# Output-weight remainders split between GpSimd and VectorE, and a plain barrier ahead of attention, in a two-layer encoder

## The edit

- Phase A's end: GpSimd signalled the barrier with a one-column memset (`sign`) and waited for its stores to land behind the barrier; now it waits for them first and then takes the barrier as the other engines do. SyncE loaded two of phase B's parameters (`sinkAll`, `rotQ`) ahead of the barrier, and its waits for the stores stood behind it, in front of the loads that needed them; now all ten parameter loads stand behind the barrier, without waits of their own.
- Phase C's output weights: VectorE subtracted all eight remainders; now it takes blocks 3, 5 and 7, and GpSimd takes 0, 1, 2, 4 and 6, in a row. VectorE's block 7 stands ahead of `bias(1)`. ScalarE rounded two blocks ahead of the first unit's transposed probabilities and four behind its output; now it rounds six there. TensorE waits for each block on the engine that made it.

```diff
--- before.py
+++ after.py
@@ -92,6 +92,8 @@
 TURN_GROUPS = 3 * NB + 1
 TAIL = 2 * BANK
 QT = P + META
+W_OUT_DVE = (3, 5, 7)
+W_OUT_POOL = (0, 1, 2, 4, 6)
 W_OUT_GROUP = (0, 0, 0, 1, 1, 1, 2, 2)
 
 X_GROUPS = ((0, 1, 2), (3, 4, 5), (6, 7), (8, 9))
@@ -292,7 +294,6 @@
         ident = m("ident", [P, P])
         half = m("half", [P, 1])
         lateK = m("lateK", [P, 16])
-        sign = m("sign", [P, 1])
         ln1T = m("ln1T", [P, 2, KD])
         stats = [m(f"stats{i}", [P, 12]) for i in range(2)]
         mv = [m(f"mv{i}", [P, 2]) for i in range(2)]
@@ -960,22 +961,12 @@
                         load_split(sp, l, "B", slice(0, 2))
                     if t >= 6:
                         load_split(sp, l, "B", slice(t - 4, t - 3))
-
-                sp.wait_ge(S("a_z"), 3 * TILES * (l + 1))
-                sp.dma_start(*small_loads(l, "B")[0]).then_inc(S("params_in"), 16)
-                sp.dma_start(*small_loads(l, "B")[1]).then_inc(S("params_in"), 16)
                 barrier(sp, phase_no(l, "A"))
 
-
-                sp.wait_ge(S("vs_out"), 16 * (9 * (l + 1)))
-                for dst, src in small_loads(l, "B")[2:]:
-                    sp.dma_start(dst, src).then_inc(S("params_in"), 16)
-                sp.wait_ge(S("sqT_out"), 16 * (TILES * (l + 1)))
+                load_params(sp, l, "B")
                 for t in range(2):
                     for dst, src in band_loads(t):
                         sp.dma_start(dst, src).then_inc(S(f"b_band_in{t % 2}"), 16)
-                sp.wait_ge(S("cqT_out"), 16 * (4 * (l + 1)))
-                sp.wait_ge(S("kv_out"), 16 * (3 * TILES * (l + 1)))
                 for i in range(2):
                     r = rows(8 + i)
                     for a in range(2):
@@ -1223,15 +1214,12 @@
                 if l == 0:
                     for i in range(2):
                         pool.wait_ge(S(f"yo_out{i}"), 16 * (TILES // 2))
-
-                pool.memset(sign[:, :], 0.0).then_inc(S("phase_done"), 1)
-                pool.wait_ge(S("phase_done"), 5 * phase_no(l, "A"))
-
-
                 pool.wait_ge(S("cqT_out"), 16 * (4 * (l + 1)))
                 pool.wait_ge(S("sqT_out"), 16 * (TILES * (l + 1)))
                 pool.wait_ge(S("vs_out"), 16 * (9 * (l + 1)))
                 pool.wait_ge(S("kv_out"), 16 * (3 * TILES * (l + 1)))
+                barrier(pool, phase_no(l, "A"))
+
                 for s in range(2):
                     pool.memset(mxc[s][:, :, :, :], 3e38)
                     pool.memset(f(SA[s][:, :, :]), 0.0)
@@ -1284,6 +1272,11 @@
                     dst = MIX[r0:r0 + NS, 512:1024].rearrange("t (h d) -> h t d", d=HD)
                     pool.dma_start(dst, mixs[n % 2][:, :]).then_inc(S(f"mixs_out{n % 2}"), 16)
 
+                def w_out_lo(k):
+                    pool.wait_ge(S("wo_hi"), KD * l + k + 1)
+                    pool.tensor_tensor(woutl[:, k, :], woraw[:, k, :], f(wouth[:, k, :]), ALU.subtract)\
+                        .then_inc(S("wo_lo"), 1)
+
                 def mix_root(s):
                     r = rows(row_tile(s))
                     pool.wait_ge(S("c_mse"), A(l, s) + 1)
@@ -1295,6 +1288,8 @@
 
                 keys_lo(0)
                 mix_root(0)
+                for k in W_OUT_POOL:
+                    w_out_lo(k)
                 for n in range(1, UNITS):
                     if n >= 2:
 
@@ -1684,12 +1679,10 @@
                 mix_sq(0)
                 params(act, (l, "E"))
                 soft(0)
-                for k in range(2):
-                    w_out_hi(k)
                 turned_hi(0)
                 mix_hi(0)
                 out_hi(0)
-                for k in range(2, 6):
+                for k in range(6):
                     w_out_hi(k)
                 for n in range(1, UNITS):
                     if n >= 2:
@@ -2268,26 +2261,22 @@
                 bias(0)
                 mix_norm(0)
                 inverse(0)
-                w_out_lo(0)
                 turned_lo(0)
                 mix_lo(0)
                 out_lo(0)
-                for k in range(1, 5):
-                    w_out_lo(k)
+                w_out_lo(W_OUT_DVE[0])
+                w_out_lo(W_OUT_DVE[1])
                 for n in range(1, UNITS):
                     if n >= 2:
                         mix_lo(n - 1)
+                    if n == 1:
+                        w_out_lo(W_OUT_DVE[2])
                     bias(n)
-                    if n == 1:
-                        w_out_lo(5)
                     if n >= 2:
                         out_lo(n - 1)
                     if n == 3:
                         rotary_lo(1)
                     inverse(n)
-                    if n == 1:
-                        w_out_lo(6)
-                        w_out_lo(7)
                     turned_lo(n)
                     mix_eps(n)
                     mix_norm(n)
@@ -2826,7 +2815,10 @@
                             pe.wait_ge(S("c_res"), A(l, s))
                     for k in range(k0, k1):
                         if s == 0:
-                            pe.wait_ge(S("wo_rest"), KD * l + k + 1)
+                            if k in W_OUT_DVE:
+                                pe.wait_ge(S("wo_rest"), len(W_OUT_DVE) * l + W_OUT_DVE.index(k) + 1)
+                            else:
+                                pe.wait_ge(S("wo_lo"), len(W_OUT_POOL) * l + W_OUT_POOL.index(k) + 1)
                         for c0 in (0, 512):
                             ins = three(YB[0:r, c0:c0 + 512], hi[:, k, 0:r], lo[:, k, 0:r],
                                         wouth[:, k, c0:c0 + 512], woutl[:, k, c0:c0 + 512], k == 0, k == KD - 1)
```

## What the kernel has to compute

```python
z = jnp.einsum('btd,de->bte', h, w_in)
cq, ckv, kr, sq, sk, sv = jnp.split(z, IN_SPLITS, axis=-1)
# two groups of heads over the chunk-causal prompt, and over each stream's cache
...
o_a = jnp.einsum('bthl,lhv->bthv', o_lat, w_uv).reshape(b, t, MLA_OUT)
mix = jnp.concatenate([rms_norm(o_a, g_a), rms_norm(o_swa, g_b)], axis=-1)
x = layer_norm(ALPHA * x + jnp.einsum('btm,md->btd', mix, w_out), ln1_g, ln1_b)
hid = jax.nn.silu(jnp.einsum('btd,df->btf', x, wg)) * jnp.einsum('btd,df->btf', x, wu)
return layer_norm(ALPHA * x + jnp.einsum('btf,fd->btd', hid, wd), ln2_g, ln2_b)
```

## Where the time went without the edit

| what | value |
| --- | --- |
| median of 3 runs | 3329.88 us (3323.12 to 3336.93) |
| the profiled execution's own time | 3323.12 us |
| its span in the trace | 3320.8 us |
| TensorE (PE) busy | 3074.2 us, 93% |
| VectorE (DVE) busy | 1526.8 us, 46% |
| ScalarE (ACT) busy | 869.8 us, 26% |
| GpSimd (POOL) busy | 832.9 us, 25% |
| mean granted TensorE clock | 0.959 of full speed |

### Its profile

The page is one execution under the profiler, slowest core; times in us unless marked ns, Lnnn a source line. Parts: engine busy times, 40 slices in busy tenths (PEclk is TensorE's granted clock), DMA queues, the critical chain, the costliest instruction groups (busy, mean ns, idle before and its releaser), DMA issues. The chain is left out here.

```text
span 3320.8 us, 46210 instructions
## 1 busy us (share of the span) xinstructions
PE 3074.2 (93%) x18240; PEld 2791.8 (84%) x18240; DVE 1526.8 (46%) x2883; ACT 869.8 (26%) x1678; POOL 832.9 (25%) x680
## 2 busy tenths in 40 slices
PE   7968888998999999999879788889999999999997
PEld 6956666877999999999879566668789999999996
DVE  6757777653222222222544677776532222222225
ACT  3333334435111111111223233344441111111111
POOL 2323333431212121111422233334212121111113
PEclk9989998999999999999989898989999999999998
DMA  4321104533111111110222211055331111111101
GB/s 161 129 78 34 33 23 153 167 124 110 45 38 42 40 44 38 38 38 25 109 97 98 69 33 33 23 159 178 110 110 42 41 43 39 38 38 38 38 25 71
DMA packets 129041, 231.68 MB, mean 70 GB/s; under 512 B 37744, under 2 KB 78960, under 8 KB 128592
## 3 DMA queue, kind: packets, MB, share of 16 engines
q1 hardware_dynamic: 118336, 198.80, 18.3%
q0 software_dynamic: 10576, 31.14, 2.4%
HBM read 175.46 MB, written 50.38 MB: 68 GB/s over the span
## 5 line engine op out<-in xcount | busy, mean ns | idle before, releaser
L2403 PE MATMUL PS<-xh,fwh 128*128 128x390 f32 (+1 forms) x2112 | 718.8, 340 | 2.0 <-DVE fwl L2309 1.4
L2404 PE MATMUL PS<-xl,fwh 128*128 128x390 f32 (+1 forms) x2112 | 720.0, 341 | 0.0
L2405 PE MATMUL PS<-xh,fwl 128*128 128x390 f32 (+1 forms) x2112 | 718.9, 340 | 0.0
L2351 DVE TENSOR_TENSOR acc<-acc,PS 128x390 f32<-128x390 f32 (+1 forms) x432 | 241.9, 560 | 420.6 <-PE PS L2405 420.6
L2329 DVE TENSOR_TENSOR gate<-PS,gate 128x390 f32<-128x390 f32 x132 | 74.4, 564 | 738.2 <-PE PS L2405 736.9
L2403 PEld LDWEIGHTS PS<-xh,fwh 128*128 128x128 f32 x2112 | 397.9, 188 | 5.1 <-DVE xl L2249 2.6
L2404 PEld LDWEIGHTS PS<-xl,fwh 128*128 128x128 f32 x2112 | 397.3, 188 | 0.4
L2405 PEld LDWEIGHTS PS<-xh,fwl 128*128 128x128 f32 x2112 | 397.3, 188 | 0.0
L2403 PE MATMUL PS<-hidh,fwh 128*128 128x390 f32 (+1 forms) x1056 | 359.5, 340 | 5.2 <-DVE hidl L2333 4.5
L2405 PE MATMUL PS<-hidh,fwl 128*128 128x390 f32 (+1 forms) x1056 | 360.8, 342 | 0.0
L2404 PE MATMUL PS<-hidl,fwh 128*128 128x390 f32 (+1 forms) x1056 | 359.4, 340 | 0.0
(11 more groups left out here) (441 smaller groups left out, 5421.1 us busy)
## 6 DMA issues: line engine op xcount, KB each, us to landing
raw<-in_W_FF SPq DMA_DIRECT2D x88, 512.0 KB, 3.2
fraw<-in_W_FF SPq DMA_DIRECT2D x44, 512.0 KB, 3.2
sqt_scratch<-sqTs POOLq DMA_DIRECT2D x18, 512.0 KB, 4.2
hc<-out_H SPq DMA_DIRECT2D x18, 512.0 KB, 3.5
out_H<-yo POOLq DMA_DIRECT2D x18, 512.0 KB, 3.0
dkraw<-in_CKVT SPq DMA_DIRECT2D x16, 520.0 KB, 4.5
QS<-sqt_scratch SPq DMA_DIRECT2D x16, 512.0 KB, 3.4
mt<-mix_scratch SPq DMA_DIRECT2D x16, 512.0 KB, 4.6
```

The source lines that it names most:

```text
L2351: dve.tensor_tensor(a, a, Tb[e % 2][:, 0:NT[i]], ALU.add).then_inc(S("f_y"), 1)
L2403: pe.matmul(out, wh, mh, start=start, stop=False)
L2404: pe.matmul(out, wh, ml, start=False, stop=False)
L2405: return pe.matmul(out, wl, mh, start=False, stop=stop)
```

## Expected

Between the two touched joints of each layer the kernel was taken as bound by TensorE or the attention chain, so delays pass to the end. 2 x 2.5 (entry) + 2 x 3 (output weights) = 11 us gave 3341 us, range 3327 to 3356.

## Timing with the edit

New time over old: 1.0065, so slower.

The changed kernel took 3354.29 us (median of 4 runs, 3350.40 to 3356.41) against 3329.78 us for the kernel before in the same comparison: 24.5 us longer, a ratio of 1.0065 with a 95% interval from 1.0044 to 1.0086. It is slower, by well under 1%. Seventeen further executions of the changed kernel had a median of 3350.66 us (3340.44 to 3362.12).

The account below looks back on a forecast made before the run.

Parts of the forecast that it names:

- The landing wait: Entry of the attention phase: GpSimd signals the barrier only after its projection stores have landed, 1.40 us later than before.
- The loads: Entry of the attention phase: SyncE issues sink and rotary loads behind the barrier, before eight `VB` loads, costing about 0.9 us.
- The mechanism at the output weights: Output weights: one engine stands still while the other reads; VectorE's three subtractions could wait up to 2.4 us each.
- the full extreme: Output weights: VectorE's waits put `bias(1)` up to 7 us late; a net loss of 3 us per layer was taken.
- The other side: Output weights: GpSimd slips between VectorE's instructions, the removed collision returns about 3 us per layer, 3328 us; no chance given.
- old collision: Ahead of the second unit's probabilities: two VectorE subtractions took 5.37 us, GpSimd's 1408-column one 3.92 us; removal returns about 3 us.

## Afterwards

### Why the prediction had the direction and missed most of the size

The forecast was 3341 us, 11 us more: 5 us at the two entries of the attention phase and 6 us at the output weights. An entry here runs from the end of GpSimd's last store issue of phase A to VectorE's first instruction of phase B, the prompt's attention. The measured 3354.29 us are 24.5 us more, a ratio of 1.0065 (1.0044 to 1.0086). That is the forecast's direction, and the time lies inside its range of 3327 to 3356 us, but near the top: the width of the range took in what the sum had left out. A loss of more than 0.5% had been given a chance of 0.30, against 0.64 for a change within 0.5%.

**Main cause: GpSimd's drain inside the barrier.** With phase A's end changed alone the kernel took 3344.11 us, 12.4 us more than the 3331.71 us that the kernel before took beside it (median of 35 runs). With nothing but the drain put in place of the one-column memset it took 3340.66 us, 9.0 us more by the medians (95% interval 1.0 to 11.3 us), and the two entries grew by 9.3 us in its trace. The changed kernel's entries grew by 15.1 us, the largest share of what its trace lost.

**The step that failed: the entry was sized at 2.5 us a layer, with the barrier taken as free.** The 2.5 us stood for the stores' landing, at 1.4 us, and two more loads, at 0.9 us. The landing wait was right: 1.39 us in the second layer. The loads were right too: `sinkAll` was issued at 1867.98 and the first `VB` load 0.87 us later. The entries with phase A's end changed alone are 2.9 us a layer longer than with the drain alone, and that is the part for which the 2.5 us stood. Between the landing and the loads the drain took 5.22 us in the first layer and 4.40 us in the second. Its price stood in the trace of the kernel before, at its other barriers. This is the line of its barrier for GpSimd (duration in ns as least, median and most):

```profile
L551 POOLq DRAIN  x4: 3254/4140/5847, 537.8 to 3316.8; - x4
```

At the barrier in question that trace had drains of TensorE, ScalarE and VectorE, of 0.96, 0.49 and 0.52 us, and none of GpSimd. A diff that turns a signal into a barrier adds that instruction on that engine, and its duration belongs in the sum.

**The drain was not new work; it was brought forward.** Two of those four drains stood at the end of phase B, where the kernel before took 5.85 us in the first layer and 5.01 us in the second. They cost nothing there, since SyncE arrived at that barrier no sooner: at 543.7 us, as GpSimd's drain ended, and at 2188.7 us, when it had ended at 2187.8. In the changed kernel, and with the entry or the drain changed alone, the drains at the end of phase B take 0.67 to 0.69 us. The changed kernel's two drains of the first layer, 5.22 and 0.67 us, make up the one of 5.85 us in the kernel before, and those of the second, 4.40 and 0.68 us, the one of 5.01. The first layer's, in the kernel before:

```profile
L551 POOLq DRAIN  x1: 5847/5847/5847, 537.8 to 537.8; - x1
```

and in the changed kernel:

```profile
L552 POOLq DRAIN  x1: 669/669/669, 548.2 to 548.2; - x1
```

So the change moved GpSimd's long drain from a barrier where SyncE's arrival hid it to one where all engines waited for it, and gained nothing at the old place, where SyncE still comes last.

**The mechanism at the output weights was right; its size was half.** The forecast named the way in which VectorE's and GpSimd's subtractions would stop each other, saw `bias(1)`, the second unit's first reduction on VectorE, up to 7 us late, and then took a net 3 us per layer. Counted from GpSimd's first subtraction of phase C, `bias(1)` came 6.7 us late in the first layer and 6.3 us in the second, and 6.1 and 5.7 us of it were left at VectorE's first residual (`hc`); GpSimd's `dv` subtraction on the way there was 0.7 us shorter, as forecast. The three VectorE subtractions took 9.67 us where three alone take 3 x 1.22 = 3.66 us; the five of GpSimd took 14.69 us where five alone take 5 x 2.40 = 12.0 us. The two sums alone make 15.7 us, and together they took 14.69 us: nearly one after the other. The Trainium skill, SBUF — State Buffer, section "Who interferes with whom", says that a VectorE instruction with two SBUF inputs contends with a GpSimd instruction that reads SBUF, that the port pair they share is an exclusive lock, and that the order of issue decides which of them blocks. The trace agrees: 3.2 us for a VectorE subtraction is its own 1.22 us and most of one GpSimd subtraction. By that rule the full extreme, not half of it, was the likely case.

**What the place of block 7 was worth.** With block 7 put behind `inverse(1)` in the kernel that has the new weights alone, the first residual came 2.7 us earlier in each layer, and was still 3.4 and 3.0 us later than in the kernel before. So the place cost nearly half of the delay in that stretch, and two subtractions held up by GpSimd the rest. Its whole time, 3338.86 us, is not told apart from the 3338.66 us with block 7 in the place of the change.

**The other side did not come.** The forecast's way to a faster kernel was that GpSimd slips between VectorE's instructions and that the end of an old collision gives back 3 us a layer. The old collision, one VectorE subtraction against GpSimd's 1408-column one, is gone: that instruction took 3.19 us where it took 3.92. The change swapped it for three collisions ahead of `bias(1)`. The 3328 us given for that way were also too low by its own terms: 2.5 us for the entry and 1.2 us for block 7, less 3 us, twice, give 3331 us.

**What stays open.** By the traces the entries and the starts of C (from GpSimd's first subtraction of phase C to the first residual) make 15.1 + 11.8 = 26.8 us (before rounding), of 30.9 us between the two spans. The rest lies in stretches without an edit, some of which differ by several us from one profiled execution to another, and the kernel before was profiled in one of its faster executions, 3323.12 us against a median of 3331.71. By the times, the entry alone adds 12.4 us and the weights alone 7.0 us, together 19.4, within the interval of the whole, 14.7 to 28.6 us. The seventeen further executions of the changed kernel, with a median of 3350.66 us, are 18.9 us above the 35 of the kernel before, close to that sum; the 24.5 us rest on four runs of each. How the loss divides is thus known to a few us, not better.

### What to carry to other kernels

Price a barrier by the drain of each engine that takes it, at the durations that other barriers of the same trace show, and ask at each of them whether the drain ended last: one that is hidden behind another engine's arrival costs its whole length where nothing hides it. Where an engine only has to say that it has issued its last work, a signal by a small instruction may be several us cheaper, provided that the waits which keep the data safe stand somewhere else. Subtractions with two SBUF inputs that move from VectorE to GpSimd were no relief here while the two engines read at the same time: add both sums as if one engine did them, and ask which wait stands behind the last of them. A busy time that stays the same after work was taken away can mean that instructions are standing still.

### What the runs showed of the hardware

How long GpSimd's drain takes depends on what GpSimd has done since its last drain. At the end of phase B, in which GpSimd issues no transfer, the drain took 0.67 to 0.69 us in the three kernels that had drained GpSimd at the end of phase A, and 5.85 and 5.01 us in the kernel before, which had not. It is not the landing of the stores: with the stores landed the drain took 5.22 and 4.40 us, and in the kernel before it took 5.85 us more than 330 us after the last store had been issued. Placed right behind the stores, its record shows 6.30 and 5.54 us, of which the first 1 us lies beside the last store's issue; SyncE went 5.25 and 4.43 us after that issue. What the drain spends its time on, and whether the transfers issued in phase A or other work there brings it, no run here shows.

The drains of the other engines at the same barrier took 0.49 to 0.96 us. Elsewhere they can be long as well: at the end of the first layer ScalarE's took 4.26 us and VectorE's 7.49 us in the kernel before.

In the clearest meeting of VectorE and GpSimd, the one that started first kept its time. In the kernel with block 7 behind `inverse(1)`, block 7 started first and took its 1.22 us, while GpSimd's `dv` took 3.96 us in place of 3.19.
